# Expert weights in 4 MB loads with 32 KB rows, three double slots in place of six

**Trace summary.** The page is one execution under the profiler, slowest core; times in us unless marked ns, Lnnn a source line. Parts: engine busy times, 40 slices in busy tenths (PEclk is TensorE's granted clock), DMA queues, the critical chain, the costliest instruction groups (busy, mean ns, idle before and its releaser), DMA issues.

```text
span 1808.4 us, 27975 instructions
## 1 busy us (share of the span) xinstructions
PE 1711.0 (95%) x11216; PEld 902.8 (50%) x11216; DVE 512.0 (28%) x1277; ACT 302.1 (17%) x677; POOL 325.6 (18%) x514
## 2 busy tenths in 40 slices
PE   6789999999999999998989999999999999999996
PEld 3347666666666665775433533435435344353342
DVE  3216145555655563113001112011020120111204
ACT  2001123323333232103000110001000101011003
POOL 0021012212221112101102204013041140220401
PEclk9899999999999999998999999999999999999999
DMA  9995277665865673742999999999999999999994
GB/s 308 407 367 167 74 219 226 193 217 182 269 215 174 218 232 107 256 163 80 400 427 427 427 428 429 428 428 429 429 428 428 429 428 429 428 428 428 429 429 178
DMA packets 174345, 578.23 MB, mean 320 GB/s; under 512 B 12042, under 2 KB 103524, under 8 KB 148586
## 3 DMA queue, kind: packets, MB, share of 16 engines
q1 hardware_dynamic: 169502, 563.93, 80.2%
q0 software_dynamic: 3472, 7.55, 1.4%
q10 hardware_dynamic: 1319, 6.02, 1.0%
HBM read 569.35 MB, written 8.35 MB: 319 GB/s over the span
## 4 chain that ended last, share of the span: by engine, by line
PE 39%; DMA 8%; issue 4%; ACT 1%; DVE 1%; POOL 0%; DVEq 0%; POOLq 0%
PE PS L2044 17%; PE PS L2078 11%; DMA ring<-in_w_up 8%; PE PS L2032 5%; PE PS L1486 4%; PE PS L2022 1%; PE PS L2068 1%; ACT xs L2114 0%; PE PS L1480 0%; DVE x L2218 0%; ACT xs L2113 0%; DVE x L2236 0%; POOL pw L2269 0%; POOL x L2296 0%; DVEq L1968 0%
## 5 line engine op out<-in xcount | busy, mean ns | idle before, releaser
L2044 PE MATMUL PS<-ring,xt 128*64 128x512 f32 x2048 | 489.6, 598 | 29.2 <-DMA ring<-in_w_up 17.3
L2044 PEld LDWEIGHTS PS<-ring,xt 128*64 128x64 f32 x2048 | 190.4, 137 | 294.8 <-issue 196.4
L2078 PE MATMUL PS<-ring,att 128*64 128x512 f32 x1024 | 227.5, 593 | 0.0
L794 PE MATMUL PS<-ring 128*64 128x320 f32 (+1 forms) x1134 | 217.6, 436 | 3.3 <-DMA ring<-in_w_in 2.8
L2283 POOL TENSOR_TENSOR x<-x,tmp 128x512 f32<-128x512 f32 (+1 forms) x84 | 106.4, 1267 | 598.6 <-DVE tmp L2172 598.6
L2078 PEld LDWEIGHTS PS<-ring,att 128*64 128x64 f32 x1024 | 116.8, 137 | 95.6 <-issue 58.3
L2172 DVE TENSOR_TENSOR tmp<-PS,catT 128x512 f32<-128x512 f32 (+1 forms) x84 | 57.9, 689 | 277.4 <-PE PS L2032 277.4
L1493 DVE COPY pick<-PS 9x64 f32<-9x64 f32 x17 | 3.8, 222 | 418.0 <-PE PS L1480 418.0
L794 PEld LDWEIGHTS PS<-ring 128*64 128x64 f32 (+1 forms) x1134 | 95.6, 148 | 44.8 <-issue 9.9
L1653 PE MATMUL PS<-catT,ring 128*128 128x320 f32 x384 | 105.3, 434 | 0.0
L2120 ACT ACTIVATE sgt<-PS 128x512 f32<-128x512 f32 x16 | 9.6, 597 | 536.7 <-PE PS L2044 536.7
(11 more groups left out here) (499 smaller groups left out, 1864.3 us busy)
## 6 DMA issues: line engine op xcount, KB each, us to landing
ring<-in_w_up SPq DMA_DIRECT2D x64, 2048.0 KB, 20.8
ring<-in_w_gate SPq DMA_DIRECT2D x64, 2048.0 KB, 19.2
ring<-in_w_down SPq DMA_DIRECT2D x64, 2048.0 KB, 22.1
ring<-in_w_ada SPq DMA_DIRECT2D x43, 2048.0 KB, 10.7
ring<-in_w_in SPq DMA_DIRECT2D x28, 1024.0 KB, 8.3
ring<-in_w_out SPq DMA_DIRECT2D x16, 1024.0 KB, 8.3
catT<-in_w_ada SPq DMA_DIRECT2D x5, 2048.0 KB, 11.5
ring<-in_w_in SPq DMA_DIRECT2D x1, 3072.0 KB, 21.5
```

Source lines behind the costliest of these rows:

```text
L794: m = nc.tensor.matmul(PS[r, j, 0:T], wbuf[:, j, k, r], hT[:, k, :], start=(k == 0), stop=(k == KT - 1), skip_group_check=True)
L2044: m = nc.tensor.matmul(PS[C * g:C * g + C, c, :], xt[:, 4 * q + k, :], unit(u, FE)[:, k, 512 * g:512 * g + 512], start=(q == 0 and k == 0) ...
L2078: m = nc.tensor.matmul(PS[C * (c % 2):C * (c % 2) + C, 4 + c // 2, :], att[:, 2 * (q % 2) + k, q // 2, :], unit(u, D)[:, k, 512 * c:512 * ...
```

**Starting point.**

| what | value |
|---|---|
| time, median of 3 | 1809.98 us (1809.1 to 1811.81) |
| the profiled execution's time | 1809.93 us |
| its span | 1808.4 us, granted clock 0.988 |
| TensorE busy | 1711.0 us (95%) |
| gate and up matmuls (L2044) | 489.6 us, first at 852.0, last at 1759.7 |
| down matmuls (L2078) | 227.5 us |
| gather matmuls (L1486) | 93.0 us |
| send-back matmuls (L2032) | 91.6 us |
| expert loads | 192 of 2048 KB; medians from issue to landing 19.2 (gate), 20.8 (up), 22.1 us (down) |
| DMA in the slices from 900 to 1750 us | 427 to 429 GB/s, share of the 16 engines 9 of 9 |

**Computes.**

```python
def _moe(h, w_router, b_router, w_gate, w_up, w_down):
    ...                               # each token gets 2 of 16 experts; rows sorted by expert, in blocks
    def run_block(args):
        toks, e = args
        xb = h[toks]
        act = jax.nn.silu(xb @ w_gate[e]) * (xb @ w_up[e])      # 2048 x 1024 each
        return act @ w_down[e]                                  # 1024 x 2048
    yb = lax.map(run_block, (row_tok.reshape(n_blocks, MOE_BLOCK), block_e))
    y = yb.reshape(R, D) * row_w[:, None]
    return jnp.zeros_like(h).at[row_tok].add(y)
```

**Modification.** Five of the six pairs of units in a block become one load each, of 4 MB with a row of 32 KB per partition, into three double slots (`load_two`, semaphores `ld_d`). Such a load is issued when both units of its slot have been used, and both its units count as landed together. The last two units of a block (10 and 11) stay loads of 2 MB with rows of 16 KB, and so do all units of the first block. The order of units becomes gate, gate, up, up. With other rows of w_gate, w_up and w_down on a partition, the gather reads its 512 columns in runs of 4 out of 8, and the transposes of the activations read with a stride of 4 elements in place of 2.

```diff
--- before.py
+++ after.py
@@ -1459,20 +1459,44 @@
         sem("e_" + n) for n in ("pick_ok t_pk xs_ev t_xt xt_ev act_ev up_ev t_at at_ev dn_ev pw_ok t_pw pw_ev "
                                 "t_sc sc_ev x_ok p2 w_own sq_ok f_own fin_own yg_ok xd_ok xs0_ev xt0_ev").split())
     ld_e = [sem(f"ld_e{j}") for j in range(6)]
+    ld_d = [sem(f"ld_d{j}") for j in range(3)]
     used = [sem(f"used{j}") for j in range(6)]
-    w_gate = A["w_gate"][0].rearrange("e (q p k) n -> e q p (k n)", q=4, p=P)
-    w_up = A["w_up"][0].rearrange("e (q p k) n -> e q p (k n)", q=4, p=P)
-    w_down = A["w_down"][0].rearrange("e (q p k) n -> e q p (k n)", q=4, p=P)
+    w_gate = A["w_gate"][0].rearrange("e (q p k) n -> e q p (k n)", q=2, p=P)
+    w_up = A["w_up"][0].rearrange("e (q p k) n -> e q p (k n)", q=2, p=P)
+    w_down = A["w_down"][0].rearrange("e (q p k) n -> e q p (k n)", q=2, p=P)
 
     def load_unit(eng, e, u):
 
-        src = (w_gate, w_up)[u % 2][at(e), u // 2] if u < 8 else w_down[at(e), u - 8]
-        eng.dma_start(ring[:, (u % 6) * UNIT:(u % 6 + 1) * UNIT], src.rearrange("e p n -> p (e n)")).then_inc(ld_e[u % 6], 16)
+        eng.dma_start(ring[:, (u % 6) * UNIT:(u % 6 + 1) * UNIT],
+                      rows_of(e, u // 2)[:, (u % 2) * UNIT:(u % 2 + 1) * UNIT]).then_inc(ld_e[u % 6], 16)
+
+    def rows_of(e, d):
+
+        src = ((w_gate, w_up)[d % 2][at(e), d // 2] if d < 4 else w_down[at(e), d - 4])
+        return src.rearrange("e p n -> p (e n)")
+
+    def load_two(eng, e, d):
+
+        eng.dma_start(ring[:, d % 3 * 2 * UNIT:(d % 3 + 1) * 2 * UNIT], rows_of(e, d)).then_inc(ld_d[d % 3], 16)
+
+    def landed(pe, b, u):
+
+        if isinstance(b, int) and b == 0:
+            pe.wait_ge(ld_e[u % 6], 16 * (u // 6) + 16)
+        elif u >= 10:
+            pe.wait_ge(ld_e[u % 6], 16 * b + 32)
+        elif u % 2 == 0 and u // 2 == 2:
+            pe.wait_ge(ld_d[2], 16 * b)
+        elif u % 2 == 0:
+            pe.wait_ge(ld_d[u // 2 % 3], 32 * b - 16 + 16 * (u // 6))
 
     shrow = ring[0:NC9, 3 * UNIT:3 * UNIT + 27 * P]
 
     def unit(u, n):
         return ring[:, (u % 6) * UNIT:(u % 6 + 1) * UNIT].rearrange("p (k n) -> p k n", n=n)
+
+    def spaced(i, c):
+        return hflat.rearrange("p (v c i m k) -> p v c i m k", v=2, c=2, i=3, k=8)[:, c // 2, :, i, :, 4 * (c % 2):4 * (c % 2) + 4]
 
     def gather(pe, b):
         pe.wait_ge(pick_ok, b + 1)
@@ -1483,7 +1507,7 @@
             if i == 2:
                 pe.wait_ge(pb_ev, b + 1)
             for c in range(4):
-                m = nc.tensor.matmul(PS[C * (c % 2):C * (c % 2) + C, 4 + c // 2, :], pick[:, i, :], hrow[:, c, i, :],
+                m = nc.tensor.matmul(PS[C * (c % 2):C * (c % 2) + C, 4 + c // 2, :], pick[:, i, :], spaced(i, c),
                                      start=(i == 0), stop=(i == 2), skip_group_check=True)
         m.then_inc(t_pk, 1)
 
@@ -1996,8 +2020,12 @@
                 load_unit(sp, 0, u)
             with sp.Fori(1, n) as b:
                 e = sp.value_load(bei[0:1, bass.ds(b, 1)], min_val=0, max_val=NE - 1)
-                for u in range(12):
-                    sp.wait_ge(used[u % 6], 2 * b + u // 6)
+                for d in range(5):
+                    for v in range(2):
+                        sp.wait_ge(used[2 * (d % 3) + v], 2 * b + d // 3)
+                    load_two(sp, e, d)
+                for u in (10, 11):
+                    sp.wait_ge(used[u % 6], 2 * b + 1)
                     load_unit(sp, e, u)
             sp.wait_ge(t_pk, n + 1)
             sp.dma_start(fg, A["final_g"].partition_broadcast(P)).then_inc(s_fg, 16)
@@ -2035,21 +2063,20 @@
             def experts(j, h):
                 b = j * 2 + h
                 pe.wait_ge(xt_ev, b + 1)
-                for q in range(4):
-                    for c in range(2):
-                        u = 2 * q + c
-                        pe.wait_ge(ld_e[u % 6], 32 * b + 16 * (u // 6) + 16)
-                        for k in range(4):
-                            for g in range(2):
-                                m = nc.tensor.matmul(PS[C * g:C * g + C, c, :], xt[:, 4 * q + k, :],
-                                                     unit(u, FE)[:, k, 512 * g:512 * g + 512],
-                                                     start=(q == 0 and k == 0), stop=(q == 3 and k == 3),
-                                                     skip_group_check=True)
-                            if k == 3:
-                                m.then_inc(used[u % 6], 1)
-                            step = 4 * q + 2 * c + k // 2
-                            if k % 2 and 1 <= step <= NBK and h == 0 and not isinstance(j, int):
-                                send_back(j, step - 1)
+                for u in range(8):
+                    c, q = u // 2 % 2, u // 4 * 2 + u % 2
+                    landed(pe, b, u)
+                    for k in range(4):
+                        for g in range(2):
+                            m = nc.tensor.matmul(PS[C * g:C * g + C, c, :], xt[:, 4 * q + k, :],
+                                                 unit(u, FE)[:, k, 512 * g:512 * g + 512],
+                                                 start=(q == 0 and k == 0), stop=(q == 3 and k == 3),
+                                                 skip_group_check=True)
+                        if k == 3:
+                            m.then_inc(used[u % 6], 1)
+                        step = 2 * u + k // 2
+                        if k % 2 and 1 <= step <= NBK and h == 0 and not isinstance(j, int):
+                            send_back(j, step - 1)
                 if h == 1:
                     pe.wait_ge(dn_ev, b)
                 gather(pe, b + 1)
@@ -2057,7 +2084,7 @@
                 pe.sem_inc(past_pe, 1)
                 for f in range(FT // 2):
                     m = nc.tensor.transpose(PS[:, 3, f * P:(f + 1) * P],
-                                            sgt[:, 256 * (f // 2) + f % 2:256 * (f // 2) + 256:2], ident[:, :])
+                                            sgt[:, f:FE // 2:FT // 2], ident[:, :])
                 m.then_inc(t_at, 1)
                 gather_turn(b + 1)
 
@@ -2072,7 +2099,7 @@
                 pe.wait_ge(xs_ev, b + 2)
                 for q in range(4):
                     u = 8 + q
-                    pe.wait_ge(ld_e[u % 6], 32 * b + 32)
+                    landed(pe, b, u)
                     for k in range(2):
                         for c in range(4):
                             m = nc.tensor.matmul(PS[C * (c % 2):C * (c % 2) + C, 4 + c // 2, :],
```

**After the run.** The kernel now needs 1.0% more time.

The changed kernel took 1828.56 us (median of 4 runs, 1826.86 to 1830.52), the kernel before 1810.82 us beside it. The ratio is 1.0101, with a 95% interval of 1.0088 to 1.0113: slower by 17.7 us.

What follows compares the result with a forecast made beforehand. The prediction took the expert stage to be bound by its DMA loads, with TensorE close behind. It summed 1810 - 6.5 + 5 + 3.65 + 3 = 1815 and predicted 1814.5 us, range 1806 to 1823.

Steps and rivals of the forecast that it cites:

- the wider rows: Expert stage: 315 of 403 MB of loads get rows of 32 KB at some 433 GB/s, saving 6 to 7 us.
- a queue that runs dry: Expert loads: the DMA engines run dry about 0.7 us a pair of blocks, 5 us over seven pairs.
- one late load: First double load after the first block: it waits about 3 us for its second down unit.
- the loop: Per pair, through the first down load's slot: 82.7 + 3.65 us TensorE, 2.0 us round trip, three 9.7 us loads; 117.5 us.
- bound by its loads: Expert stage: 16 DMA engines busy throughout at 429 GB/s, TensorE close behind, idle 1.24 us before a unit.
- the grain: Double slots, begun when two units have landed and given back when two are used, lose most of the rows' gain.
- The tail: At the end: the last gate and up load lands as 4 MB, putting 3.65 us more work behind the last landing.
- The strongest way to end on the other side: Slots return just in time, nothing runs dry, only 3.65 us stands against 6.5: 1807 us; faster by over 0.2% had chance 0.2.

**Why the direction was right and the size was not.**

The forecast was 1814.5 us, in a range of 1806 to 1823, with slower as the likeliest outcome: 6.5 us saved by the wider rows, 5 us lost to a queue that runs dry in seven pairs of blocks, 3.65 us more work behind the last landing, and 3 us for one late load. The changed kernel took 1828.6 us, 17.7 us more than the kernel before.

The main cause: three slots that are begun only when 4 MB have landed, and given back only when both units of 2 MB have been used, tie the loads to TensorE in one loop per pair of blocks. It runs from the landing of the last up load of one block, through the down product, the whole next block and half of its down product, to the issue of the load that follows into the slot of the first down load, and over three loads to the next such landing. Before, the DMA engines set the pair with 117.5 us, and they were full; now they run dry once a pair (13% to 74% busy in six windows of 3 us), and the loop sets the pair, with 118.1 to 120.1 us. With all loads back to 2 MB and the rest of the change kept the kernel took 1811.0 us, and with only the loads into the slot of the first down load back at 2 MB, which ended the dry moments, 1813.5 us, against 1828.6 us.

Point by point:

- That the stage is bound by its loads, and that the grain takes back what wider rows give, was right. That wider rows run faster is likely but not settled: between the dry moments the loads ran at 429 to 434 GB/s in five stretches of 110 to 112 us, where the kernel before had 428 to 429, and a forecast of 433 for the wider rows fits; but with only the loads of the middle slot back at 2 MB, and three of five wide loads kept, the rate was 427.
- The loop was placed rightly, and one of its terms was too small. From TensorE's start on the last up load (1173.44) to the issue that follows the first half of the down product (1259.89) it was 86.45 us; the forecast had 82.7 + 3.65 = 86.35. From that issue to the start on the third load (1291.84) it was 31.95 us; three loads of 9.7 us leave 2.8 us for issue and landing, where 2.0 us had been taken, the time of one store of 32 KB in another stage. Why it is 2.8 us no run shows. So a pair without a fall of the clock takes 118.4 us (1173.44 to 1291.84), not 117.5. With an extra matmul ahead of the wait, which keeps the clock up, the seven pairs took 828.2 us in all (942.32 to 1770.55) against 822.4 before (937.93 to 1760.30): 5.9 us. The forecast also took too little from its own loop: ten loads of 9.7 us and four of 4.89 us fill 116.5 of its 117.5 us, which leaves the queue dry for about 1 us a pair, not 0.7, and would have made its sum 1817.
- The step that failed is that TensorE's clock was left out of the sum: the forecast had TensorE's work at one speed throughout. A wait of 2.6 us was foreseen nowhere, although the grain of 4 MB makes it: a load takes 9.7 us to land and 7.1 us to work off, which leaves 2.6. Behind seven waits of 2.55 to 3.27 us the granted clock fell to the lower of its two levels (1.2 of 2.4 GHz; 0.50 from 1292 to 1295 us) for a while; it was 0.83 in the mean over 10 us, and 32 records took 8.51 to 8.79 us in place of 7.09. Five of the seven stood at the last up load, the landing that closes the loop, and there the pair grew by nearly as much: from one start on that load to the next it took 121.3 us in the first pair and 119.5 to 119.8 us in four more, where it took 118.1 and 118.4 us without a fall. The other two were followed by one more wait for a load, which took up what they cost. One matmul of 1.1 us ahead of the wait for the last up load in each pair, and ahead of two more waits in the first, took all seven falls away (the gate and up matmuls are 487.8 us busy with it, 498.3 without), and the time went from 1828.6 to 1819.0 us: 9.5 us, over half of the loss. Before, waits of 1.25 us had left the clock at its upper level.
- The tail was right in size. The forecast had 3.65 us more work behind the last landing; it enters at the step from the first block to the second, which took 60.31 us with the extra matmul against 56.75 before, so 3.6 us. With all loads of 2 MB the kernel took 1811.0 us, and with TensorE beginning two of them only when both had landed (late begin) 1814.2 us, a step of nearly the same size.
- The 3 us that the first double load after the first block was to wait did not come. The load into the slot of the first down load was issued at 897.37 us, and the DMA engines stayed full around it:

```profile
895.00:900.00 5.00, 5.00 (x26) 3.16 (x24) 0.00 (x0) 0.00 (x0) 0.33 (x1) 1.00 0.99 426
900.00:905.00 5.00, 5.00 (x26) 2.61 (x24) 0.00 (x0) 0.88 (x1) 0.00 (x0) 1.00 0.99 426
```

In sum, from one trace of each kernel: 5.9 us (seven pairs of the loop without the clock), 3.6 us (the first step), 7.9 us (the clock, from the end of the first block's gate and up products to that of the last block's: 896.4 us against 888.5 with the extra matmul) and 1.3 us behind that, where matmuls ran slower once more, make 18.7 of the 18.8 us between the two profiled executions; the medians differ by 17.7. That the kernel with the extra matmul ends within 5 us of the forecast is in part luck: 3 us that did not come stand against seven pairs that were some 7 us too short.

The Trainium skill, on its page "TensorE: Matmul & The Clock Gate", section "HAM oscillation — how this bites in real kernels", tells of waits for loads between pieces of work after which each piece starts at the lower clock. The trace agrees in kind, with seven falls behind waits of 2.55 to 3.27 us for loads, though not every such wait ended in one. The waits that the section draws take about 3 to 5 us; here shorter ones were followed by a fall, and the measurement decides.

The strongest way to end on the other side, that slots come back just in time and nothing runs dry, at 1807 us, was not met by the change. With all loads of 2 MB, and two of them issued only when the units in both their places had been used (late give-back), no dry moment came and the kernel took 1808.2 us; but its rows were of 16 KB, so it is not that outcome.

Left open: whether late begin and late give-back together, on loads of 2 MB, cost the whole 17.7 us was not tried; that both are needed rests on the two runs with one of them and on the dry moment, and whether a load of 4 MB costs something by its size alone stays open with it. Nor is it settled why the wider rows showed no gain with the loads of the middle slot at 2 MB (427 GB/s).

**What to carry to other kernels.**

Where TensorE follows close behind the DMA engines, what a larger load saves per byte (here about 1% at best: 429 to 434 GB/s against 428 to 429) must outweigh the depth that it takes from the ring by landing and coming back as a whole. Before merging loads, close the loop on paper: from a landing through all work up to the give-back of the slot that is needed next, plus the loads until the next such landing, plus issue and landing as the queue in question shows them. And compare a load's landing time with the time to work it off: the difference is TensorE's wait. In this kernel the clock fell behind most waits of 2.6 us for a load and behind none of 1.25 us, so where the wait grows like this, the clock belongs in the sum if TensorE's work lies on the loop.

**What the runs showed that was not expected.**

- A matmul more ahead of TensorE's long waits made the kernel 9.5 us faster: the wait for the last up load was 1.58 us in place of 2.62 us, and the granted clock 1.00 in place of 0.83 over 10 us.
- Waits of the same length did not always end in a fall: in the changed kernel, behind 2.62 us the 32 records took 7.09 us at 1173 us and 8.78 us at 1291 us. The pairs of 118.1 and 120.1 us differ mostly by that. With the extra matmul, two waits of 2.54 and 2.47 us ended without a fall; ahead of the last matmuls, a wait of 2.19 us ended in one with the change (5.34 us) and in none before it (3.64 us). What decides is not settled here.
- The lower clock was harmless where the engines stayed full: with late begin alone, on loads of 2 MB, it fell too (0.83 from 1404 to 1414 us), and pairs took 117.3 us on average, against 117.5 before the change.
